# Moving one modulation piece, rotating over six PSUM banks, and reordering the start of each layer in a two-layer attention and mixture-of-experts kernel

**Profiler page.** How to read it: one execution, slowest core, us unless ns; L and a number is a source line. 1 busy time by engine, 2 the same in 40 slices (tenths; PEclk the granted TensorE clock), 3 DMA queues, 4 the chain that set the end, 5 groups by cost and what they waited for, 6 DMA issues and landing times.

```text
span 1349.0 us, 27810 instructions
## 1 busy us (share of the span) xinstructions
PE 1065.7 (79%) x11134; PEld 687.9 (51%) x11134; DVE 501.3 (37%) x941; ACT 359.6 (27%) x764; POOL 92.5 (7%) x94
## 2 busy tenths in 40 slices
PE   1699898998893698989989178899892998888780
PEld 0377685555442354545545168787641554544440
DVE  0571325765144222223223474017724222222223
ACT  1431205557111111211211541306711211111111
POOL 2100000000101000000000212500001000000001
PEclk9799999999996798999999578899995999999985
DMA  9978659760926599998996622138007799999953
GB/s 294 292 198 221 219 226 328 287 238 28 326 82 278 190 397 341 393 370 337 394 364 226 234 56 94 47 107 316 1 3 300 295 389 394 391 381 393 387 186 106
DMA packets 89289, 340.87 MB, mean 253 GB/s; under 512 B 13722, under 2 KB 50664, under 8 KB 66662
## 3 DMA queue, kind: packets, MB, share of 16 engines
q1 hardware_dynamic: 61478, 292.98, 58.8%
q0 software_dynamic: 9568, 25.94, 6.1%
q10 hardware_dynamic: 18144, 20.47, 4.8%
HBM read 313.23 MB, written 26.13 MB: 252 GB/s over the span
## 4 chain that ended last, share of the span: by engine, by line
PE 42%; DMA 31%; DVE 9%; issue 6%; ACTq 4%; ACT 4%; POOL 1%; SPq 1%; DVEq 0%; POOLq 0%
DMA big<-hbuf 20%; PE bank L804 10%; PE bank L940 6%; PE bank L802 5%; PE bank L893 4%; ACTq L1310 4%; PE bank L775 3%; PE bank L924 3%; PE bank L757 3%; PE bank L843 3%; DMA ring<-in_w_mod_dram 3%; PE bank L882 3%; DMA ring<-in_w_up_dram 2%; DMA h_t<-in_w_up_dram 2%; DMA rows<-modd 2%
## 5 line engine op out<-in xcount | busy, mean ns | idle before, releaser
L940 PE MATMUL bank<-ring,big 128*32 128x256 f32 x3520 | 248.1, 396 | 8.8 <-DMA h_t<-in_w_up_dram 3.3
L940 PEld LDWEIGHTS bank<-ring,big 128*32 128x32 f32 x3520 | 130.4, 114 | 87.3 <-issue 23.9
L804 PE MATMUL bank<-ring_parts,h_t_parts 128*128 128x384 f32 (+3 forms) x512 | 150.0, 373 | 17.7 <-DVE ring_parts L566 9.3
L1785 DVE COPY big<-big 32x1024 f32 (+1 forms) x78 | 85.6, 1097 | 116.2 <-issue 46.8
L1795 DVE TENSOR_TENSOR big<-big,bank 64x256 f32<-64x256 f32 x74 | 31.3, 423 | 241.5 <-ACT big L1299 241.5
L804 PEld LDWEIGHTS bank<-ring_parts,h_t_parts 128*128 128x128 f32 x512 | 100.8, 206 | 30.9 <-issue 18.9
L1299 ACT ACT_TABLE_LOAD x37 | 47.5, 1283 | 230.0 <-issue 212.3
L924 PE MATMUL bank<-ring,big 128*32 128x256 f32 x1760 | 108.0, 386 | 0.0
L906 PE MATMUL bank<-cst,big 32*128 32x32 f32 x608 | 51.7, 225 | 59.1 <-DVE big L1785 58.9
L804 PE MATMUL bank<-ring_parts 128*128 128x384 f32 (+3 forms) x256 | 94.8, 370 | 0.0
L775 PE MATMUL bank<-cst,h_tok 128*128 128x128 f32 x368 | 57.3, 301 | 46.9 <-ACT h_tok L1115 31.9
(11 more groups left out here) (212 smaller groups left out, 1332.6 us busy)
## 6 DMA issues: line engine op xcount, KB each, us to landing
ring<-in_w_mod_dram SPq DMA_DIRECT2D x24, 2048.0 KB, 10.8
ring<-in_w_gate_dram SPq DMA_DIRECT2D x24, 2048.0 KB, 19.3
ring<-in_w_up_dram SPq DMA_DIRECT2D x24, 2048.0 KB, 16.3
ring<-in_w_down_dram SPq DMA_DIRECT2D x24, 2048.0 KB, 14.7
big<-hbuf ACTq DMA_DIRECT2D x82, 128.0 KB, 11.6
hbuf<-big ACTq DMA_DIRECT2D x296, 32.0 KB, 8.0
ring<-in_w_in_dram SPq DMA_DIRECT2D x6, 1536.0 KB, 9.0
hbuf<-zeros SPq DMA_DIRECT2D x3, 2816.0 KB, 24.4
```

The lines of the kernel that those rows point to most:

```text
L804: mm = pe.matmul(dst[:, lo:n], h[:, k, i * P:(i + 1) * P], w[:, k, lo:n], **flags)
L940: mm = pe.matmul(gu[32 * j:32 * j + 32, 0:256], hgt[:, k, :], w[:, k, 256 * (j % 2):256 * (j % 2) + 256], start=(k == 0), stop=(k == KD - ...
L1785: dve.tensor_copy(hg[0:BLOCK, :].rearrange("r (k p) -> r k p", k=KD), hg_ring[0:BLOCK, at].rearrange(by_row, k=KD)).then_inc(hg_ready[l], 1)
```

**Old kernel.**

| what | before |
| --- | --- |
| time, median of 3 runs (lowest to highest) | 1344.75 us (1343.55 to 1350.88) |
| profiled execution, its own time | 1350.88 us |
| its span in the profile | 1349.0 us |
| TensorE busy | 1065.7 us, 79% |
| VectorE busy | 501.3 us, 37% |
| ScalarE busy | 359.6 us, 27% |
| GpSimd busy | 92.5 us, 7% |
| modulation products (L757), TensorE | 51.3 us in 24 pieces of 16 matmuls |

**Task.**

```python
mod = silu(c) @ w_mod[l] + b_mod[l]                    # (1024) @ (1024, 6144), also for c_ctx
sh1, sc1, g1, sh2, sc2, g2 = split(mod, 6)
h = rms_norm(x, norm_attn[l]) * (1 + sc1) + sh1        # hc for the context tokens likewise
qa, ka, va, qb, kb, vb, qc, kc, vc = split_proj(h @ w_in)   # 1024 x 2560
# qc, kc: RMSNorm of each head, then rotary; qb, kb: rotary; then three kinds of attention
x = x + g1 * (mixed @ w_out[l])
tokens = rms_norm(x, norm_ffn[l]) * (1 + sc2) + sh2
x = x + g2 * moe(tokens)                               # 16 experts, 2 for each token
```

**Change tried.** One more modulation piece is computed during the input projection of layer 0 (after product 25, the last of group C, and ahead of group E), and the later pieces move one place forward. The rotation of PSUM banks in the input stage is over six banks and not seven. On ScalarE and VectorE, the per-head normalisation of group F's tiles (`squares`, `gqa_rows`) is interleaved with the preparation of token tiles 2 and 3, in another order in layer 0 than in layer 1. In layer 1 the low parts of group D are made by GpSimd and not by VectorE.

```diff
@@ mod_pieces_after
         ks = [i for i, p in enumerate(in_products(0)) if p[0] in "DABCE" and len(p[0]) == 1][1::3]
-
-        del ks[4]
         i = ks.index(n) if n in ks else None
     else:
-        i = 5 + n // 2 if n % 2 == 0 else None
+        i = 6 + n // 2 if n % 2 == 0 else None
@@ psum_products
-    def rotate(key, of=6):
-        order.append((key, turn[0] % of))
+    def rotate(key):
+        order.append((key, turn[0] % 6))
...
-                    rotate(("tr1", l, t, half), 7)
+                    rotate(("tr1", l, t, half))
...
-                rotate(("F", l, t), 7)
+                rotate(("F", l, t))
...
-                rotate(key, 7)
+                rotate(key)
@@ ScalarE
-                for t in range(2, TILES):
-                    stats(t)
-                    modulated(t)
-                squares(0)
-                high_parts("D")
-                squares(1)
+                if l == 0:
+                    for t in range(2, TILES):
+                        stats(t)
+                        squares(t - 2)
+                        modulated(t)
+                    high_parts("D")
+                else:
+                    stats(2)
+                    modulated(2)
+                    stats(3)
+                    squares(0)
+                    high_parts("D")
+                    modulated(3)
+                    squares(1)
@@ VectorE
-                for t in range(2, TILES):
-                    first_norm(t)
-                    modulated(t)
-                gqa_rows(0)
-                low_parts(dve, l, "D")
-                gqa_rows(1)
+                if l == 0:
+                    for t in range(2, TILES):
+                        first_norm(t)
+                        gqa_rows(t - 2)
+                        modulated(t)
+                else:
+                    first_norm(2)
+                    modulated(2)
+                    first_norm(3)
+                    gqa_rows(0)
+                    modulated(3)
+                    gqa_rows(1)
+                if LOW_BY_VECTOR[l]:
+                    low_parts(dve, l, "D")
@@ GpSimd
                 if not LOW_BY_VECTOR[l]:
-
-                    pool.wait_ge(w_split[l], 4)
-                    for g in IN_ITEMS[2:]:
+                    for g in IN_ITEMS[1:]:
                         low_parts(pool, l, g)
```

**Predicted.** TensorE was taken to set the pace in the input stages, product after product. The terms 10 + 1 + 3 + 2.5 + 1 - 3.5 gave +14, so 1359 us, range 1350 to 1366 us.

**Outcome.** The edit cost 1.6% of the run time.

The changed kernel took 1365.7 us (median; 1362.05 to 1369.77) beside 1346.95 us for the kernel before. The ratio is 1.0155, with a 95% interval of 1.0113 to 1.0197: slower, by some 21 us by the ratio. The 1365.7 us is the median of four executions; all 19 on record for the changed kernel have a median of 1368.0 us (1360.04 to 1378.06), and the ratio goes with these. The profiled execution took 1369.37 us, with a span of 1367.6 us; that of the kernel before had 1349.0 us, and at 1350.88 us it was the slowest of its four executions. In the table the "first combine" of a layer is the first of VectorE's operations that add the experts' outputs to the residual, ahead of the layer's input stage.

What follows compares the result with a forecast made beforehand.

Steps and rivals of the forecast that it cites:

- the extra piece pushes E's weights into C's slot: Layer 0 input stage: E's load starts only when C's last product ends, about 178.78 us; net +10 us.
- +1 us after that wait: Layer 0 input stage, after the idle time before group E: TensorE's clock may need to rise again, +1 us.
- The return before the second norm: Last modulation piece done a unit pair earlier; the 2.50 us transpose wait and some output-weight load go: -3.5 us.
- the piece itself leaves the attention: The moved piece, 2.1 us, hides inside the wait for E's weights and leaves the attention; counted within the net +10.
- GpSimd's low parts of D just arrive: Layer 1 input stage: D's low parts made by GpSimd come just in time; no cost of their own in the sum.
- 3 for the banks at group A: Input stages: with six banks A's first product waits for ScalarE's third D tile copy; +2 us layer 0, +1 layer 1.
- 2.5 and 1 for the reordering in the two layers: Head normalisation ahead of tiles 2 and 3 delays F's third and fourth products: net +2.5 us layer 0, about +1 layer 1.
- 7.5 us for the move: The moved modulation piece's terms together: +10 for E's load wait, +1 for the clock, -3.5 before the second norm.
- the rival by which E's load is no bottleneck: E's slot free earlier than read, and earlier head normalisation saves both layers' bank waits: 1342 us; chance of faster 0.04.

**Why the direction was right and the size too small.**

**The main cause.** The changed kernel was slower by 1.55% (1.13 to 1.97). About half of it is the moved modulation piece, and there the ring slot of another load and not the piece's work. The other half is GpSimd's low parts, which held up VectorE, and the rotation over six banks. With the piece moved and nothing else the kernel took 1356.92 us against 1346.84 (+0.85%). With the same order of work on TensorE, but group E's weights in the slot that they had before and issued first, it took 1349.48 us (+0.14%, interval -0.17 to 0.46). One more item in a rotation over three slots pushed E's weights into the slot of group C, so their load was issued at 184.75 us, when C was done, and not at 157.00 us. The place in the queue was not what held it: the load ahead of it was issued by 163.3 us. Then load (6.69 us), high part (1.48) and low part (1.77) stood end to end in front of TensorE.

**That step was right.** The prediction held that the extra piece pushes E's weights into C's slot, and that E then starts some 12 us after C's last product; it started 10.6 us after it (184.74 to 195.35). The load took 6.69 us and not the 7.7 that the prediction took.

**The clock was mis-sized.** The prediction had +1 us after that wait. E's first three products took 15.21 us at a granted clock of 0.82, where they had 12.4 us at 1.00: 2.8 us. The Trainium skill, "TensorE: Matmul & The Clock Gate", section "What's actually happening", says that the throttled state is the default and activity releases it. The trace agrees: 10.55 us with 1.78 us of work lay ahead of the slow stretch, and with E's weights in their old slot, where E followed without a gap, the same products took 12.69 us. Two more slow stretches, on the first products of group A (8.23 us against 5.75) and group B (7.33 against 5.72), look like effects of the change when just the two profiles are compared. They need nothing of it: the two kernels in which the stage is unchanged up to there show them as well (8.53 and 8.51 us, 7.33 and 7.35 us).

**The return before the second norm was right in kind and somewhat small.** The prediction took back 3.5 us, since the last modulation rows arrive earlier. From the output projection to the first expert product it was 104.6 us before and 99.0 after, 5.6 us less; of the other kernels those with the moved piece have 98.5 to 99.4, those without it 102.5 to 105.5. So some 3 to 7 us came back. That the piece itself leaves the attention (2.1 us by the prediction) was not seen: the attention took 148.0 us before and 147.9 after. It varied from 146.6 to 151.3 us between the kernels run, so 2 us can't be told there.

**The step that failed: "GpSimd's low parts of D just arrive", at no cost.** They arrived in time, and still cost, as they held VectorE. While GpSimd subtracted (4.5 and 5.0 us), VectorE's add took 3.76 us in place of 0.69 and its cast 3.02 in place of 0.43, 5.66 us in all, both ahead of what TensorE waited for. With the subtractions on VectorE and everything else the same, the add and the cast took 0.69 and 0.43 us, and the stage to the attention scores of layer 1 was 3.7 us shorter (151.7 to 148.0). By the times, the kernel with all of the change but the moved piece was at +0.86%, and without GpSimd's part too at +0.30%: 0.56% (0.19 to 0.93), about 7.5 us. The profiles of these last two have the stage at 153.1 and 148.0 us, 5.1 us. So the traces show 3.7 and 5.1 us of that, within the interval; but the same stage took 144.9 to 147.8 us in three kernels that leave it alone, so the size stays open within some us. What is shown is the mechanism, by the two operations and the two F products behind them.

The Trainium skill, "SBUF — State Buffer", section "Who interferes with whom", says that GpSimd's only pair of SBUF ports is shared with VectorE and held for a whole instruction, that a VectorE instruction with two SBUF inputs contends with a GpSimd one that reads SBUF, that copies and casts can contend too, and one with at most one SBUF input outside the two-port modes does not. The trace agrees in each: the add has two SBUF inputs, the cast reads and writes SBUF, and operations with PSUM as their source ran at their usual 0.41 us and 1.47 us (four of them) beside GpSimd.

**Banks and order: right direction, one term not seen.** For six banks, the reordered head normalisation and GpSimd's part together the prediction had +6.5 us (3 for the banks at group A, 2.5 and 1 for the reordering in the two layers). Banks and reordering alone measured +0.30% (0.09 to 0.50), 1.2 to 6.7 us, so 6.5 is at the upper end. The wait at group A in layer 0 was sized right: from the first modulation piece of the input stage to A's first product it was 18.0 us before and 20.0 after, ended by ScalarE's copy as forecast. The 2.5 us for the reordering in layer 0 did not show: that piece starts at 97.1 us before and 96.9 after (96.4 to 98.4 in the four kernels with the new order). In layer 1, with D's low parts on VectorE, A's first product came 1.4 us later than before, where 2 were forecast. What the prediction did not separate is how much depends on their being made together: with six banks alone the kernel took 1363.32 us against 1349.43 (+0.99%), as TensorE waits 8.2 us in each layer for one bank. The reordering frees it earlier and so gives back some 9 us.

**The sum.** Forecast: 7.5 us for the move (10 + 1 - 3.5), 6.5 for banks and order, 0 for GpSimd, 14 in all. Measured: 11.4 (0.85% of 1346.84), 4.0 (0.30% of 1349.43) and 7.5, together 23, beside 21 for the whole change. For the move the profiles account for less than its time: 10.6 us until E starts, 2.8 for the clock and 5.6 back make 7.8, where the time has 11.4 (8.2 to 14.7); the rest stays open. The time, 1365.7 us, came out at the top edge of the range of 1350 to 1366 us, and the median of all 19 executions, 1368.0 us, above it. What the forecast lacks is above all the cost of GpSimd's low parts, and the rival by which E's load is no bottleneck and the time falls to 1342 us is refuted.

**What to carry to other kernels.**

Where slots or banks are dealt in rotation, one more item in the order moves every later one; print the plan before and after and look for a load whose slot is now held until just before its use. Judge a smaller ring of banks and the order that frees them together, since here the one cost 13 us without the other and 4 with it. Work moved to GpSimd is not free just because GpSimd is idle: look at what VectorE does in SBUF in the same microseconds.

**What the runs showed of the hardware.**

A GpSimd subtraction of 128x2048 float32 from SBUF took 4.5 to 5.0 us and stretched VectorE's 0.69 us add to 3.76 us and its 0.43 us cast to 3.02 us; the same subtraction took 2.29 us on VectorE. TensorE's granted clock was at its lower level for part of group A's first product in all seven other kernels (0.65 to 0.76 on average, against 1.00), also in the two in which the stage is unchanged up to there (8.53 and 8.51 us, against 5.75): a difference of 2 to 3 us in one stage between single profiles may be the clock's alone.
